# Attention in tiles of 8 grid rows by 16 columns, norms and rotation moved into the projection stage, keys turned once per group, loops written out

**Profile.** One profiled execution on the slowest core, in us unless ns is written; L12 is line 12 of the kernel. 1 busy time (PEld: TensorE's weight loads), 2 busy tenths in 40 slices (PEclk: granted clock), 3 DMA queues, 4 the chain that ended last, 5 costly groups with the idle time before them and its releaser, 6 DMA issues.

```text
span 2393.9 us, 33515 instructions
## 1 busy us (share of the span) xinstructions
PE 2261.1 (94%) x12618; PEld 1971.0 (82%) x12618; DVE 1744.8 (73%) x1423; ACT 1435.5 (60%) x1318; POOL 375.0 (16%) x269
## 2 busy tenths in 40 slices
PE   8998888999899199999999999999999999999998
PEld 8998788999887188888878878878888887888886
DVE  3222666777543688888888878888888888888886
ACT  5211666555532177677667666766766766777674
POOL 0020766555000300000010010000001001000000
PEclk9999999999999599999999999999999999999999
DMA  6222120000121779999998998998999999899993
GB/s 187 60 52 37 32 78 1 2 0 1 59 100 71 307 275 400 354 384 370 356 399 345 354 390 326 406 356 329 400 352 375 364 353 404 339 365 388 353 392 114
DMA packets 165965, 612.27 MB, mean 256 GB/s; under 512 B 36440, under 2 KB 45784, under 8 KB 165848
## 3 DMA queue, kind: packets, MB, share of 16 engines
q1 hardware_dynamic: 161240, 593.77, 64.7%
q0 software_dynamic: 4608, 16.78, 2.7%
HBM read 593.73 MB, written 20.68 MB: 257 GB/s over the span
## 4 chain that ended last, share of the span: by engine, by line
PE 61%; DVE 4%; ACT 2%; issue 1%; DMA 0%; POOL 0%; DVEq 0%; POOLq 0%; ACTq 0%
PE e_acc L1390 58%; DVE e_wl L1310 2%; ACT e_wh L1239 2%; PE e_turn L1351 2%; PE e_turn L1344 1%; DVE e_idxs L1262 0%; DVE e_vals L1261 0%; DVE squares L1263 0%; DMA squares<-hn,e_idx 0%; PE e_turn L1330 0%; POOL out L1204 0%; DVE squares L1301 0%; DVE e_xl L1281 0%; ACT e_xh L1252 0%; DVE squares L1274 0%
## 5 line engine op out<-in xcount | busy, mean ns | idle before, releaser
L1310 DVE TENSOR_TENSOR e_wl<-e_raw,e_wh 128x2816 fp32r<-128x2816 f32 (+1 forms) x429 | 1180.0, 2762 | 231.5 <-ACT e_wh L1239 228.7
L1239 ACT CAST e_wh<-e_raw 128x2816 fp32r<-128x2816 f32 (+1 forms) x432 | 989.7, 2298 | 316.2 <-PE e_acc L1390 306.0
L1390 PE MATMUL e_acc<-e_wh,e_xh 128*128 128x512 f32 (+1 forms) x1536 | 419.5, 381 | 18.7 <-issue 13.5
L1390 PE MATMUL e_acc<-e_wl,e_xh 128*128 128x512 f32 (+1 forms) x1536 | 413.8, 378 | 0.0
L1390 PE MATMUL e_acc<-e_wh,e_xl 128*128 128x512 f32 (+1 forms) x1536 | 411.2, 376 | 0.0
L1390 PEld LDWEIGHTS e_acc<-e_wh,e_xh 128*128 128x128 f32 x1536 | 276.9, 189 | 71.4 <-issue 18.2
L1390 PEld LDWEIGHTS e_acc<-e_wh,e_xl 128*128 128x128 f32 x1536 | 283.9, 189 | 46.4
L1390 PEld LDWEIGHTS e_acc<-e_wl,e_xh 128*128 128x128 f32 x1536 | 283.6, 189 | 45.9
L1204 POOL DMA_INDIRECT out<-squares,e_idx x16 | 55.9, 3495 | 1335.5 <-DVE squares L1301 1335.5
L1390 PE MATMUL e_acc<-e_wh,e_hh 128*128 128x512 f32 x704 | 224.7, 400 | 3.8 <-PE e_turn L1344 3.4
L1390 PE MATMUL e_acc<-e_wl,e_hh 128*128 128x512 f32 x704 | 218.0, 391 | 0.0
(11 more groups left out here) (145 smaller groups left out, 2504.3 us busy)
## 6 DMA issues: line engine op xcount, KB each, us to landing
e_raw<-in_w_gate SPq DMA_DIRECT2D x128, 1408.0 KB, 9.7
e_raw<-in_w_up SPq DMA_DIRECT2D x128, 1408.0 KB, 10.5
e_raw<-in_w_down SPq DMA_DIRECT2D x176, 1024.0 KB, 5.9
p_w<-in_w_in SPq DMA_DIRECT2D x9, 1024.0 KB, 6.1
p_x<-in_x SPq DMA_DIRECT2D x8, 512.0 KB, 3.7
m_wo<-in_w_out SPq DMA_DIRECT2D x8, 512.0 KB, 6.6
proj<-in_x SPq DMA_DIRECT2D x8, 512.0 KB, 7.7
out<-proj SPq DMA_DIRECT2D x8, 512.0 KB, 2.6
```

The source lines that it names most:

```text
L1239: nc.scalar.copy(slot(wh[m % SPLIT], n_of(m)), slot(raw[m % RING], n_of(m))).then_inc(hi_ok, 1)
L1310: nc.vector.tensor_tensor(slot(wl[m % SPLIT], n_of(m)), slot(raw[m % RING], n_of(m)), slot(wh[m % SPLIT], n_of(m)).bitcast(F32), ALU.subtr ...
L1390: ins = nc.tensor.matmul(a[:, c, 0:cw], x[:, kt, :], w[m % SPLIT][:, base + c0:base + c0 + cw], start=(start and s == 0), stop=(stop and s ...
```

**Timings so far.**

| what | value |
|---|---|
| median of 3 runs | 2398.08 us (2397.13 to 2400.45) |
| the profiled execution, its own time | 2395.71 us |
| span of that execution in the profile | 2393.9 us |
| PE busy | 2261.1 us, 94% |
| DVE busy | 1744.8 us, 73% |
| ACT busy | 1435.5 us, 60% |
| POOL busy | 375.0 us, 16% |
| DMA, mean over the span | 256 GB/s, 612.27 MB |

**Task.**

```python
u = rms_norm(x, norm1_g)
qa, ka, va, qb, kb, vb = split(u @ w_in)          # w_in: 1024 x 2304
qa, ka = rms_norm(qa), rms_norm(ka)               # 8 heads of 64, gain per column
# group A: each query of the grid attends to a clamped window of 8 rows x 16 columns
s = q_r @ k_window * 64**-0.5 + rpb[row offset, column offset]
out_a = softmax(s) @ v_window
# group B: 8 query heads share 2 key/value heads, all 1,024 keys
qb, kb = rope(rms_norm(qb)), rope(rms_norm(kb))   # adjacent-pair rotation by row and column
out_b = softmax(qb @ kb.T * 64**-0.5) @ vb
x = x + concat(rms_norm(out_a), rms_norm(out_b)) @ w_out
# then 16 experts, each picks its 128 best tokens
x = x + expert_choice_swiglu(rms_norm(x))         # 1024 -> 2816 -> 1024 per expert
```

**Modification.** A tile of queries becomes a block of 8 grid rows by 16 columns. In group A it is scored against 12 rows by 32 columns, 384 keys, read from the turned keys by a strided view; all tiles have this width, with six variants of mask and bias. The values that go with such a block of keys are written to DRAM after the projection, laid out by block, and loaded back per head. Input, output and the normalised rows are moved by the new order of tokens. The norms and the rotary part are applied to whole weight groups during the projection (ACT squares, DVE sums, POOL scales and rotates), in a new order of the groups; the gains of group A are applied where the turned queries are copied. In group B a head turns its queries alone, and the keys once for every four heads. The hardware loops of the projection (on PE), the attention and the experts are written out. The diff, cut to its core:

```diff
-def key_tiles(t):
-
-    if t < 2:
-        return 0, 4
-    if t > 5:
-        return 4, 4
-    return t - 2, 5
...
+BR, BC = 8, 16
+KR, KC = 12, 32
+KW = KR * KC
+NVAR = 6
+VT = 16
+SEQ = (6, 7, 8, 4, 2, 0, 3, 1, 5)
+KSTART = (0, 8, 24, 32)
...
+def variant(t):
+
+    rb, cb = place(t)
+    return 3 * rb + (0, 1, 1, 2)[cb]
+
+
+def tile_rows(tensor, t):
+
+    rb, cb = place(t)
+    return tensor.rearrange("(rb r cb c) d -> rb cb r c d", rb=2, r=BR, cb=4)[rb, cb]
...
+def group_columns(proj, n, tiles, width=GW):
+
+    s = SEQ[n]
+    if s >= 4:
+        return proj[:, tiles, s * GW:s * GW + width].rearrange("p t (h d) -> p t h d", d=HD)
+    heads = proj[:, tiles, s % 2 * 4 * P:(s % 2 + 1) * 4 * P].rearrange("p t (h d) -> p t h d", d=P)
+    return heads[:, :, :, s // 2 * HD:(s // 2 + 1) * HD]
...
-                sp.dma_start(w32[:, n % 2], w_src[:, :, n * GW:(n + 1) * GW]).then_inc(w_in[n % 2], 16)
+                sp.dma_start(w32[:, n % 2], w_src[:, :, SEQ[n] * GW:(SEQ[n] + 1) * GW]).then_inc(w_in[n % 2], 16)
...
+            for t in range(NT):
+                sp.dma_start(tile_rows(d["vn"], t)[:, :, 0:256], proj[:, t, NV0:NV0 + 256]).then_inc(v_out, 16)
+            sp.wait_ge(v_out, 16 * NT)
+            for c, k0 in enumerate(KSTART):
+                src = d["vn"].rearrange("(g r q) e -> g r q e", g=4, r=4)[:, :, k0:k0 + KC, 0:256]
+                sp.dma_start(d["vp"][c, :, :, :, 0:256], src).then_inc(vp_out, 16)
...
+            def normalise(n, c):
+
+                w = part_of(n) // HD
+                pool.wait_ge(prep.reduced, reductions(n, c))
+                rs = chunk_stats(prep.rs, n, c)
+                own.link(nc.gpsimd.tensor_tensor(rs, chunk_stats(prep.ssq, n, c), prep.pw[:, 0:4 * w], ALU.pow))
+                x = chunk(proj, n, c)
+                own.link(nc.gpsimd.tensor_tensor(x, x, rs.rearrange("p (t h) -> p t h", h=w).unsqueeze(3).to_broadcast([P, 4, w, HD]), ALU.mult))
+                if n > 2:
+                    return
+                which = 0 if n < 2 else 1
+                swapped = xt[:, c, 0:4 * part_of(n)].rearrange("p (t h d) -> p t h d", t=4, d=HD)
+                pair = lambda a, o: a.rearrange("p t h (c two) -> p t h c two", two=2)[:, :, :, :, o]
+                table = lambda k: cs[:, which, k, 4 * c:4 * c + 4].unsqueeze(2).to_broadcast([P, 4, w, HD])
+                for o in range(2):
+                    sn = cs[:, which, 1, 4 * c:4 * c + 4].rearrange("p t (c two) -> p t c two", two=2)[:, :, :, o]
+                    ins = nc.gpsimd.tensor_tensor(pair(swapped, o), pair(x, 1 - o),
+                                                  sn.unsqueeze(2).to_broadcast([P, 4, w, HD // 2]), ALU.mult)
+                own.link(ins)
+                own.link(nc.gpsimd.tensor_tensor(x, x, table(0), ALU.mult))
+                own.link(nc.gpsimd.tensor_tensor(x, x, swapped, ALU.add))
...
+                if n not in (3, NG - 1):
+                    act.wait_ge(acc_act, (n + 1) * NT // 2)
+                    act.wait_ge(acc_dve, (n + 1) * NT // 2)
+                    for c in range(2):
+                        if reductions(n, c) > 1:
+                            act.wait_ge(prep.reduced, reductions(n, c) - 1)
+                        out = sq[:, 0:4 * part_of(n)].rearrange("p (t h d) -> p t h d", t=4, d=HD)
+                        nc.scalar.activation(out, chunk(proj, n, c), ACT.Square).then_inc(prep.squared, 1)
...
+                if n not in (3, NG - 1):
+                    for c in range(2):
+                        dve.wait_ge(prep.squared, reductions(n, c))
+                        flat = chunk_stats(prep.ssq, n, c)
+                        nc.vector.tensor_reduce(flat, sq[:, 0:4 * part_of(n)].rearrange("p (n c) -> p n c", c=HD), AX, ALU.add).then_inc(summed, 1)
+                        dve.wait_ge(summed, reductions(n, c))
+                        nc.vector.tensor_scalar(flat, flat, 1.0 / HD, EPS, ALU.mult, ALU.add).then_inc(prep.reduced, 1)
...
-            with pe.Fori(0, (NG - 1) // 2) as i:
+            for i in range(0, (NG - 1) // 2):
...
+        def turns(j):
+
+            if j < NH:
+                return [("qk", 0), ("qk", 1)]
+            if j % 4:
+                return [("q", 0), ("q", 1)]
+            return [("q", 0), ("k", 0), ("q", 1), ("k", 1)]
...
+        def count(kind):
+
+            return NT if kind == GQ else 3
...
-        def heads(eng, body):
-
-
-            for kind in (NA, GQ):
-                with eng.Fori(0, NH // 2 - 1) as i:
-                    for b in range(2):
-                        body(kind, 2 * i + b, b, kind)
-                body(kind, NH - 2, 0, kind)
-                body(kind, NH - 1, 1, GQ if kind == NA else None)
+        def heads(body):
+
+
+            for j in range(2 * NH):
+                kind, h = divmod(j, NH)
+                body(kind, h, h % 2, None if j == 2 * NH - 1 else (j + 1) // NH)
...
+            def load_raw(h):
+                for r in range(BR):
+                    lo, hi = max(0, r - 3), min(15, 11 + r) + 1
+                    t = d["rows"]
+                    src = bass.AP(t.tensor, t.offset + (h * 15 + lo + 3 - r) * GRID_W * PAD_W + 47,
+                                  [[PAD_W - 1, BC], [GRID_W * PAD_W, hi - lo], [1, 48]])
+                    sp.dma_start(raw[r * BC:(r + 1) * BC, h % 2, lo:hi, :], src).then_inc(raw_in[h % 2], 16)
+
+            def load_v(h):
+                src = d["vp"].rearrange("c g r q e -> (r q) (c g) e")[:, :, h * HD:(h + 1) * HD]
+                sp.dma_start(vh[h % 2][:].rearrange("p c g e -> p (c g) e"), src).then_inc(v_in[h % 2], 16)
...
+                for v in range(NVAR):
+                    a0, b0 = (4, 0)[v // 3], (16, 8, 0)[v % 3]
+                    shape = lambda x: x.rearrange("p (r c) -> p r c", c=KC)
+                    ins = nc.gpsimd.tensor_tensor(shape(bias[:, b, v, :]), raw[:, b, a0:a0 + KR, b0:b0 + KC],
+                                                  shape(mask[:, v, :]), ALU.add)
...
+                at, w = {"qk": (h * P, P), "q": (GQ0 + h * HD, HD), "k": (GK0 + h // 4 * HD, HD)}[what]
                 for c in range(4):
-                    ins = nc.tensor.transpose(flat[:, c * P:(c + 1) * P], qk[:, b, 4 * piece + c, :], ident[:])
+                    ins = nc.tensor.transpose(flat[0:w, c * P:(c + 1) * P], proj[:, 4 * piece + c, at:at + w], ident[:])
...
+                rb, cb = place(t)
+                for half in range(2 if kind == GQ else 1):
+                    if kind == GQ:
+                        out = spsum[t % 2][:, half, :]
+                        keys = lambda k: k[keys_of(kind, h)][:, half * 512:(half + 1) * 512]
+                    else:
+                        out = spsum[t % 2][:, 0, 0:KW].rearrange("p (r c) -> p r c", c=KC)
+                        keys = lambda k: k[b][:].rearrange("p (r c) -> p r c", c=GRID_W)[:, 4 * rb:4 * rb + KR, KSTART[cb]:KSTART[cb] + KC]
+                    nc.tensor.matmul(out, q1[b][:, q], keys(k1), start=True, stop=False)
+                    ins = nc.tensor.matmul(out, q1[b][:, q], keys(k2), start=False, stop=True)
...
+                    v = vh[h % 2][:, cb, rb + c, :] if kind == NA else proj[:, c, GV0 + h // 4 * HD:GV0 + (h // 4 + 1) * HD]
+                    ins = nc.tensor.matmul(opsum[b][:, t, :], probT[t % 2][:, c * P:(c + 1) * P], v, start=(c == 0), stop=(c == n - 1))
...
+                nc.vector.tensor_tensor_reduce(out=negs[:, t % 2, :], in0=spsum[t % 2][:, 0, 0:KW], in1=bias[:, b, variant(t), :],
+                                               scale=-1.0, scalar=3.0e38, op0=ALU.add, op1=ALU.min, accum_out=m).then_inc(maxed, 1)
...
-                sp.dma_start(d["hn"][t * P:(t + 1) * P, :], hn[:, t % 2, :]).then_inc(stored[t % 2], 16)
+                sp.dma_start(tile_rows(d["hn"], t), hn[:, t % 2, :]).then_inc(stored[t % 2], 16)
...
-            body(0, True, False)
-            with eng.Fori(1, E // 2 - 1) as i:
-                body(i, False, False)
-            body(E // 2 - 1, False, True)
+            for i in range(E // 2):
+                body(i, i == 0, i == E // 2 - 1)
...
```

More of the change, by code:

```diff
@@ L68, in constants @@
     rope = np.stack([cc, ss]).astype(np.float32)
[L69 to L78, removed]
+    rope = rope.reshape(2, 2, BR, 4, BC, HD).transpose(0, 1, 3, 2, 4, 5).reshape(2, S, HD)
+    r, c = np.arange(BR)[:, None, None, None], np.arange(BC)[None, :, None, None]
+    kr, kc = np.arange(KR)[None, None, :, None], np.arange(KC)[None, None, None, :]
+    masks = []
+    for rb in range(2):
+        for cb in (0, 1, 3):
+            qrow, qcol, krow, kcol = 8 * rb + r, 16 * cb + c, 4 * rb + kr, KSTART[cb] + kc
+            r0, c0 = np.clip(qrow - 4, 0, 8), np.clip(qcol - 8, 0, GRID_W - 16)
+            ok = (krow >= r0) & (krow < r0 + 8) & (kcol >= c0) & (kcol < c0 + 16)
+            masks.append(np.broadcast_to(ok, (BR, BC, KR, KC)).reshape(P, KW))
     return {
         "ident": np.eye(P, dtype=np.float32),
-        "rope": rope,
```

(149 more changed lines are left out.)

222 lines of the change are left out of this document (102 added, 120 removed).

**Predicted.** PE was taken as busy throughout group B and 90% in group A, where a chain over three engines would then bind. Terms -42 (group A) + 4 (its start) - 5 (group B) - 2 (projection) - 12 (experts) = -57 us: 2341 us, range 2312 to 2370.

**Outcome.** Faster: a run takes 0.5% less time than it did.

The changed kernel took 2390.69 us (median of 20 runs, 2373.32 to 2400.35) against 2398.5 us before (20 runs, 2395.4 to 2409.98), a ratio of 0.995 over all runs, with an interval of 0.9932 to 0.9967 (the two medians alone give 0.997). The forecast was 2341 us. The profiled execution of after took 2373.89 us, with a span of 2372.1 us, and belongs to the lower of two clusters: 8 of the 20 runs lie between 2373.3 and 2380.2 us at a mean granted PE clock of 0.972 to 0.975, and the other 12 between 2388.2 and 2400.4 us at 0.962 to 0.967. So the profile explains the lower cluster only, and the distance from there to the median needs an explanation of its own.

What follows compares the result with a forecast made beforehand.

Steps and rivals of the forecast that it cites:

- room for norms: In the projection: ACT, DVE and POOL have room to take the norms, and its loop edges give 2 us.
- Group A, 42 us less work: Group A's steps: 2.47 us each before, taken as 1.8 us after, so 64 steps save about 42 us.
- The count of instructions per step, 17.5 to 12: PE in group A: turns 4.5 to 3, value instructions 9 to 6, scores 3 to 2, query/key turns stay 1.
- PE would no longer be the limit alone: Group A after: 1.51 us of PE work, 1.5 us estimated for ACT, chained over three engines; 1.8 us per step taken.
- The start of group A, 4 us added: Ahead of the first maximum: wider mask, eight bias loads per head and six mask additions add 4 us.
- Group B, 5 us gained: Group B keeps its turns and value products; cheaper loads of turned queries and fewer splits save 5 us.
- The experts, 12 us gained: Experts' hardware loop edge: PE waited 13.5 us for issue in five places; writing it out saves 12 us.
- The feared late code: Experts: written-out code reaches PE late, 25 waits of 3.0 us (75 us), time 2416 us; chance of slower 0.06.

**Why the prediction was wrong.**

The forecast was 2341 us, a gain of 57 us; measured were 2390.69 us, a gain of 7.8 us. The kernel was faster, as forecast, but by 0.3% and not by 2.4%. Three steps of the forecast failed. The projection was said to have room for the norms and to gain 2 us, and it lost 20 us. A step of group A (the scores, softmax and values of one tile in one head) was taken to save 0.67 us, and it saved 0.52 us. And nothing was put down for the clock that PE is granted when a lighter step leaves it waiting; that costs, as far as the runs tell, about 20 us in 12 of 20 runs.

The main cause is that the change made PE wait more ahead of the experts, in two places. In the projection DVE was slowed beside POOL's rotation, and x was loaded later. In group A the granted clock falls again and again from its full level (2.4 GHz) to the half (1.2 GHz), to 0.76 of the full one on average in the stretches that show it. With one matmul that nobody reads added to each step of group A the kernel took 2375.96 us, where without it it took 2394.58 us on another chip. With the rotary part left out and x loaded by consecutive rows as well it took 2355.23 us.

- **The projection, "room for norms", 2 us gained.** It lost 20 us, the largest miss of the sum. The busy shares were read as room, but DVE was slowed where it ran together with POOL: 8 instructions took 11.28 us instead of 3.28 us, PE idled 6.9 us behind the chain of sums, squares and read-outs, and its clock fell to 0.83 over 20 us behind that. With the rotary part left out the last projection matmul started at 235.5 us instead of 249.3 us. The loads of x by blocks of the grid were not priced at all: with consecutive rows PE waited 8.9 us for x instead of 17.9 us and the last projection matmul started 11.4 us earlier. The two overlap a little: both edits together gave 226.6 us. Why the load by blocks lands later stays open; its issue took 0.60 us instead of 0.33 us.
- **Group A, 42 us less work.** It was 31.7 us. The count of instructions per step, 17.5 to 12, held. The times of a step did not. The one before was taken as 2.47 us, from the densest stretch of 20 us; a head of 8 steps took 21.0 us, which is 2.63 us per step. The one after was taken as 1.8 us; the heads took 16.3 to 17.8 us in the profile, 2.11 us per step on average. The estimate added up what ACT does in a step, 1.5 us, and so had the load of the splits of queries and keys, but not the wait that they make: DVE's three instructions for a split, 2.4 us, stand between two of its maxima. ACT's exponentials start 2.3 to 3.1 us apart where a split stands between them, and 1.0 to 2.2 us apart where none does (283 to 302 us).
- **PE's clock in group A, not in the sum.** The forecast said that PE would no longer be the limit alone, and put nothing down for what its idle time does to its clock. PE was busy for 85 to 90% of the stretches of group A before, and for 78% of the time between 285 and 402 us after. Two profiles, of kernels that differ from after in the projection alone (no rotary part; x by consecutive rows), show a granted clock of 0.76 to 0.78 from 325 to 385 us and heads of 20.5 us. That the upper cluster of after itself is of this kind was not seen in a profile of such a run; it is concluded from the clocks (0.962 to 0.967) and from the added matmul, with which all 8 runs of two kernels had 0.976 to 0.978. The Trainium skill, "TensorE: Matmul & The Clock Gate", section "What's actually happening", says that the clock is set by how busy PE has been recently; the runs agree. What decides whether and when a run falls into the long heads stays open. The profile of the kernel before has one such stretch of 10 us in group A, at a clock of 0.85, with one head of 22.1 us instead of 21.1 us.
- **The start of group A, 4 us added.** It was 5.9 us. The six mask additions took 5.75 us ahead of the first step and the two of before 3.6 us, which is 2.15 us; most of the rest is that they began 13.2 us instead of 9.1 us after the last projection matmul, when the loads of bias and mask had landed.
- **Group B, 5 us gained.** It was 0.7 us. PE is busy for all of each stretch with the same turns and value products, so what DVE, ACT and POOL saved there was off the path. One head took 29.4 us before and 29.2 us after, and the head in which the keys are turned 30.1 us.
- **The experts, 12 us gained.** It was 15.8 us, and 14.8 us came back with the hardware loop put back alone: this step was right. The feared late code did not come: no wait for issue is among the waits of PE's matmuls there.

Put together, +20.0 + 5.9 - 31.7 - 0.7 + 0.5 - 15.8 is the -21.8 us of the profiled run, which is one of the lower cluster. The 17 us from there to the median are put down to the clock in group A, by the reasoning above. With both losses mended the kernel is 14 us from the forecast. Its profile puts 12 us of that in the heads of group A (30.4 us gained there, forecast 42) and 4 us in group B; the start of group A and the projection's 2 us that did not come add 4 us, and the experts give as much back.

**What to carry to other kernels.**

When a change takes work off PE in a stage that is bound by a chain over several engines, look at the granted clock of that stage and at the clocks of many runs, not of one profile: if the runs fall into two clusters, an added matmul that nobody reads is a cheap test, and here the median with it was 19 us lower. Before work is moved to POOL into a stage where "DVE has room", look for DVE instructions there with two inputs in SBUF, and for an in-order engine that would wait behind them. The edges of a hardware loop cost here what PE's waits for issue say, and writing the loop out gave about that back: the waits were 13.2 us in all, and the stretch became 14.8 us shorter.

**What the runs showed of the hardware that was not expected.**

- The same group A ran at heads of 16.3 to 17.8 us or of 20.5 us, with nothing edited in it; the granted clock was 0.91 to 1.00 in stretches of the one and near 0.76 in the other. Mending the projection brought the profiled run into the second form: with x by consecutive rows the projection gained 11.4 us and group A, from the first turn to the end of its last head, took 150.5 us instead of 136.5 us.
- More PE work came with a lower median, 2375.96 us instead of 2394.58 us on another chip: there are 56 added matmuls between 285 and 402 us, 393 ns each from start to end, with PE busy for 85% there instead of 78% and the clock at 1.00 instead of 0.97.
- DVE's instructions with two SBUF inputs took 3.4 times as long beside POOL's multiplications (11.28 us against 3.28 us for eight). Its reduction, with one input, took 1.22 us beside a POOL instruction on 128x16 numbers and 1.21 us alone.
